# Hybrid decoder block: the first head pair's projections placed between the tiles of the input norm, and later weight loads held

## What was changed

The events of the first pair are ordered by groups of 512 tokens (q, k, v of group 1 with those of the meta tokens, then group 2, 3, 4) instead of all q, all k, all v. TensorE issues group 1 after the transposes of tile 6, group 2 after tile 10, group 3 after tile 14, and group 4 after tile 16; ScalarE evicts each group at the same place of its own order. The transposes use banks 0 and 1 instead of 6 and 7, which are now in the ring. GpSimd issues the first pair's weights, builds the two tap matrices, and issues the other loads later: the first GLU weights once tile 8 is scaled (`s_xn` at 9), the second pair's and the second GLU weights once `s_xn` is 16.

```diff
-    order = [(ev, -1) for ev in proj(0)]
+    order = [(("q", 0, cg) if kind == "q" else (kind, 0, g), -1) for cg in range(1, 5)
+             for kind, g in ([("k", 0), ("v", 0)] if cg == 1 else []) + [("q", cg), ("k", cg), ("v", cg)]]
...
+        def first_proj(cg):
+
+            return [e for e in ends_at[-1] if e["g"] == cg or (cg == 1 and e["g"] == 0)]
...
         # act_norm
-                    act.activation(out=uT[:, :, c0:c1], in_=bank_bf(6 + t % 2)[:, :, :rows_of(t)], func=AF.Copy).then_inc(s_utA, 1)
+                    act.activation(out=uT[:, :, c0:c1], in_=bank_bf(t % 2)[:, :, :rows_of(t)], func=AF.Copy).then_inc(s_utA, 1)
+                if t >= 6 and t % 4 == 2 or t == 16:
+                    for e in first_proj(t // 4):
+                        act_event(act, e)
...
         # dve_norm
-                    dve.tensor_copy(out=uT[:, :, c0:c1], in_=bank_bf(6 + t % 2)[:, :, :rows_of(t)]).then_inc(s_utD, 1)
+                    dve.tensor_copy(out=uT[:, :, c0:c1], in_=bank_bf(t % 2)[:, :, :rows_of(t)]).then_inc(s_utD, 1)
...
         # pe_norm
-                    tr = pe.transpose(bank_bf(6 + t % 2)[:, c, :r], xn[t % 4][:r, c * 128:(c + 1) * 128], ident[:r, :r])
+                    tr = pe.transpose(bank_bf(t % 2)[:, c, :r], xn[t % 4][:r, c * 128:(c + 1) * 128], ident[:r, :r])
                 tr.then_inc(s_tr, 1)
+                if t >= 6 and t % 4 == 2 or t == 16:
+                    cg = t // 4
+                    wait_uT(pe, range(4 * cg + 1))
+                    for en, part in pieces_at[-1]:
+                        if events[en] in first_proj(cg):
+                            pe_piece(pe, en, part)
...
         def pe_attention(pe):
             wait_uT(pe, range(17))
-            for en, part in pieces_at[-1]:
-                pe_piece(pe, en, part)
...
         def act_attention(act):
             ya = 0
             act.wait_ge(s_cpv, 16)
-            for e in ends_at[-1]:
-                act_event(act, e)
...
         def pool_attention(pool):
             pool_proj_weights(pool, 0)
             for c in range(2):
-                pool_glu_weights(pool, c)
+                pool_taps(pool, c)
+            pool.wait_ge(s_xn, 9)
+            pool_glu_weights(pool, 0)
+            pool.wait_ge(s_xn, 16)
             pool_proj_weights(pool, 1)
-            for c in range(2):
-                pool_taps(pool, c)
+            pool_glu_weights(pool, 1)
```

More of the change, by code:

```diff
@@ L342, in build_program, with ring, wait_ring, proj_done @@
         block = es.enter_context(nc.Block())
+        event_at = {(e["kind"], e["c"], e["g"]): e["n"] for e in events}
+        ends_at = {}
+        for e in events:
+            if e["kind"] != "st":
+                ends_at.setdefault(e["unit"], []).append(e)
+        pieces_at = {}
+        for unit, en, part in pieces:
+            pieces_at.setdefault(unit, []).append((en, part))
+        fa_after, fd_after, emptied = {}, {}, {}
+        na = nd = 0
+        for e in events:
+            if e["kind"] == "ga":
+                nd += 1
+                emptied[e["pos"]] = ("D", nd)
+            elif e["kind"] == "st":
+                nd += 2
+                emptied[e["pos"]] = emptied[e["pos"] + 1] = ("D", nd)
+            else:
+                for i in range(e["nb"]):
+                    na += 1
+                    emptied[e["pos"] + i] = ("A", na)
+            fa_after[e["n"]], fd_after[e["n"]] = na, nd
+        def ring(p):
+            return bank(5 + p % 3)
+        def wait_ring(pe, e):
+            for p in range(e["pos"], e["pos"] + e["nb"]):
+                if p >= 3:
+                    who, count = emptied[p - 3]
+                    pe.wait_ge(s_fa if who == "A" else s_fd, count)
+        def proj_done(fc):
+            return fa_after[event_at[("v", fc, 4)]]
+        def v_tiles(vg):
+            return [0] if vg == 0 else list(range(4 * vg - 3, 4 * vg + 1))
+        def first_proj(cg):
+            return [e for e in ends_at[-1] if e["g"] == cg or (cg == 1 and e["g"] == 0)]
         def wait_uT(e, tiles):
@@ L443, in build_program @@
         s_pc = sem("pc")
[L446 to L484, removed]
         def pe_piece(pe, en, part):
```

## The computation

```python
u = rms_norm(h, pre_mix_g)          # h: 16 meta tokens + 2048 tokens, 1024 channels
p = u @ w_in                        # GLU of the convolution, q, k, v, gates
y_conv = conformer_conv(p_glu, ...) # a * sigmoid(gate), 31 taps, layer norm, silu, matmul
y_attn = stick_breaking_attention(q, k, v) @ w_attn_out
mix = (g_conv * y_conv + g_attn * y_attn) @ w_o
h = h + rms_norm(mix, post_mix_g)
a, b = split(rms_norm(h, pre_ffn_g) @ w_ffn_in)
h = h + rms_norm((silu(a) * b) @ w_ffn_out, post_ffn_g)
```

## Where the time went without the edit

| | before |
|---|---|
| time, median of 3 (range) | 1967.49 us (1966.58 to 1967.84) |
| profiled execution, time | 1964.9 us |
| its span, slowest core | 1963.4 us (cores 1942.6 to 1963.4) |
| PE / DVE / ACT / POOL busy | 77% / 60% / 51% / 12% |
| mean granted clock, slowest core | 0.881 |

### Profiler output for the unedited kernel

How to read it: one execution, slowest core, us unless ns; L and a number is a source line. 1 busy time by engine, 2 the same in 40 slices (tenths; PEclk the granted TensorE clock), 3 DMA queues, 4 the chain that set the end, 5 groups by cost and what they waited for, 6 DMA issues and landing times.

```text
span 1963.4 us, 31405 instructions; the slowest of 8 cores (1942.6 to 1963.4 us)
## 1 busy us (share of the span) xinstructions
PE 1513.4 (77%) x9928; PEld 679.4 (35%) x10056; DVE 1180.9 (60%) x1500; ACT 1002.5 (51%) x1541; POOL 236.5 (12%) x332
## 2 busy tenths in 40 slices
PE   1787788777888788845432379999599899999998
PEld 1433334233333333421110134444244344444443
DVE  4398899898998989987779722222323233233212
ACT  4576667676766667768787512122334144143211
POOL 4001111101020110011232121110011000000000
PEclk9999889898998899965555589999799999999999
DMA  9297969687868587687677672451576343342231
GB/s 197 53 120 119 113 108 118 107 120 104 124 103 119 98 114 116 113 159 144 147 158 143 171 92 28 43 86 58 178 196 180 129 150 129 141 160 108 106 130 43
DMA packets 425744, 236.79 MB, mean 121 GB/s; under 512 B 375520, under 2 KB 400224, under 8 KB 417904
## 3 DMA queue, kind: packets, MB, share of 16 engines
q0 software_dynamic: 121840, 134.76, 33.4%
q1 hardware_dynamic: 303744, 100.02, 28.1%
HBM read 179.53 MB, written 34.60 MB: 109 GB/s over the span
## 4 chain that ended last, share of the span: by engine, by line
PE 41%; DVE 21%; DMA 15%; issue 11%; ACT 6%; SPq 4%; DVEq 1%; POOL 0%; ACTq 0%; POOLq 0%
DVE left L876 16%; PE pp L1175 13%; PE pp L994 11%; DMA attT<-att 8%; PE pp L1187 8%; PE pp L520 3%; DVE att L897 2%; PE pp L1149 2%; SPq L927 2%; DMA wsl<-wo_bf 2%; SPq L916 2%; DMA xt<-x 1%; DMA wsl<-wffin_bf 1%; DMA ls<-yc_d 1%; ACT nt L796 1%
## 5 line engine op out<-in xcount | busy, mean ns | idle before, releaser
L876 DVE TENSOR_TENSOR_SCAN left<-nt,left 128x513 bf16<-128x513 f32 x384 | 482.3, 1299 | 5.3 <-ACT nt L796 4.9
L799 ACT ACTIVATE tk<-pp 128x1024 bf16<-128x1024 f32 (+2 forms) x320 | 287.9, 900 | 207.4 <-DVE att L897 205.8
L796 ACT ACTIVATE nt<-pp 128x1024 f32<-128x1024 f32 (+2 forms) x320 | 289.7, 905 | 55.0 <-PE pp L743 24.8
L1175 PE MATMUL pp<-u2T,wsl 128*128 128x512 bf16 x1378 | 309.1, 380 | 10.6 <-DVE hT L1297 5.3
L739 PE MATMUL pp<-kp,qp 64*128 64x512 bf16 (+3 forms) x640 | 131.5, 405 | 154.0 <-ACT tk L799 135.5
L897 DVE TENSOR_TENSOR att<-tk,left 128x1024 bf16<-128x1024 bf16 (+2 forms) x320 | 200.0, 625 | 54.3 <-DMA attT<-att 54.3
L876 DVE TENSOR_TENSOR_SCAN left<-nt 128x129 bf16<-128x129 f32 (+3 forms) x256 | 197.4, 814 | 54.1 <-ACT nt L796 53.8
L1297 DVE TENSOR_TENSOR hT<-pp,sl 128x512 bf16<-128x512 f32 x88 | 60.3, 690 | 254.4 <-PE pp L1175 241.5
L1175 PEld LDWEIGHTS pp<-u2T,wsl 128*128 128x128 bf16 x1408 | 136.7, 98 | 177.3 <-issue 18.2
L1234 ACT ACTIVATE sl<-pp 128x512 f32<-128x512 f32 x88 | 52.2, 597 | 225.7 <-PE pp L1175 221.0
L1187 PE MATMUL pp<-wfo,hT 128*128 128x512 bf16 x690 | 151.8, 379 | 5.8 <-DVE hT L1297 5.1
(11 more groups left out here) (117 smaller groups left out, 1694.0 us busy)
## 6 DMA issues: line engine op xcount, KB each, us to landing
wsl<-wffin_bf POOLq DMA_DIRECT2D x44, 1024.0 KB, 5.4
wsl<-wo_bf POOLq DMA_DIRECT2D x16, 1024.0 KB, 6.6
wffin_bf<-w_ffn_in POOLq DMA_DIRECT2D x22, 512.0 KB, 7.6
xt<-x SPq DMA_DIRECT2D x16, 512.0 KB, 8.8
yc_d<-yst POOLq DMA_DIRECT2D x32, 256.0 KB, 4.0
ls<-yc_d POOLq DMA_DIRECT2D x32, 256.0 KB, 3.7
la<-yc_d POOLq DMA_DIRECT2D x32, 256.0 KB, 5.8
h<-x SPq DMA_DIRECT2D x16, 512.0 KB, 5.7
```

Of the source, the lines that this page charges most:

```text
L796: act.activation(out=nt[k % 3][:, :, 512 - w:512], in_=z[:, :, 512 - w:512], func=AF.Sigmoid, scale=-0.125).then_inc(s_nt, 2)
L799: act.activation(out=tk[k % 3][:, :, 512 - w:512], in_=z[:, :, 512 - w:512], func=AF.Sigmoid, scale=0.125).then_inc(s_tk, 1)
L876: dve.tensor_tensor_scan(out=left[:, par, i, hh, 513 - w:514][:, ::-1], data0=nt[k % 3][:, hh, 512 - w:513][:, ::-1], data1=nt[k % 3][:, h ...
L1175: mm = pe.matmul(bank(2 * r + k), w[:, kc, 256 * k + fi * 128:256 * k + (fi + 1) * 128], u2T[g % 2][:, kc, :], start=kc == 0, stop=kc == K ...
```

## Expected

The norm stage was taken as bound by the arrival of x, slowed by weight loads. First attention unit near 78 instead of 91 us, 13 us less: 1967.5 - 13 = 1954 us, range 1945 to 1962.

## Timing with the edit

The edit saved 0.53% of the run time.

| | before | changed |
|---|---|---|
| time, median (all executions) | 1967.66 us | 1959.34 us |
| ratio, 95% interval | | 0.9947 [0.9927, 0.9966] |
| profiled execution, time | 1964.9 us | 1961.87 us |
| its slowest core | 1963.4 us | 1960.3 us |
| first attention unit starts, mean of the 8 cores | 90.3 us | 78.3 us |

The medians take in one execution of the kernel before and two of the changed kernel in which one die ran at a lower clock and the time was 6 to 7% longer; the ratio leaves these out, and the medians without them are 1967.5 and 1956.5 us. The ratio makes about 10.4 us of gain. The last two rows are read from the same two profiled executions: the start moved by 12.0 us, and in this execution the rest became 5.6 us longer.

A forecast was written before the change was run, and what follows sets the result against it.

The forecast's parts named there:

- What held x: Norm stage: x tiles take 11.53 us to land because the weight loads' queue takes 38.6% of DMA engine time in 100 us.
- tile 6 transposed near 28 us instead of 38.5: Norm stage: with the weight queue freed, tile 6's transposes come near 28 us instead of 38.5.
- x landing in about 6 us: Norm's DMA: with the weight queue freed, x tiles land in about 6 us instead of 11.5.
- a period of 15 us: Projection groups between norm tiles: 7 us of heads, multiply, transposes plus 8 us per group; groups end near 37, 52, 67.
- 11 us behind the third group: End of the norm: tiles 15 and 16, their copies and the last group take 11 us; first unit near 78.
- The turns: ScalarE works in order and waits for a projection group after tiles 6, 10, 14, so groups and norm largely alternate.
- 6 us for them: TensorE: a group's 16 q and k matmuls cost about 6 us when it starts after a pause.
- The attention behind only shifts.: Attention after the first unit, bound by VectorE, keeps its length and only moves with the 13 us earlier start.
- The held weights: First attention units: later-issued weights arrive by then; the slow case had second pair and second convolution channel costing some 5 us.

## Afterwards

### Why the prediction was right in its time, and which steps missed

The forecast was 1954 us, 13 us under the kernel before; measured were 1959.34 us as the median of all executions and a ratio of 0.9947 [0.9927, 0.9966], some 10.4 us, and on a second chip 0.9943, 11.2 us.

**Main cause.** The attention starts earlier: at 78.3 us instead of 90.3 (means of the cores), 76.8 us on the second chip. The norm itself became longer, its last copy starting at 69.6 us instead of 64.0, but from there to the first unit only 8.7 us pass instead of 26.3, since three of the four groups of projections are done by then. It takes both parts of the change. With the projections moved alone the start came 2.6 us earlier (ratio 0.9986 [0.9969, 1.0003]), with the loads held alone 1.4 us (0.9978 [0.9957, 0.9998]), and with both 12.0 to 13.5 us (0.9947 and 0.9943). Each part removes what keeps the other from paying. Without held loads, x keeps ScalarE waiting ahead of the first group (9.81 us at tile 4 and 5.54 us at tile 8, core 3), where no projection covers it. Without groups between the tiles, the GLU loads let go after tile 8 meet the x tiles that follow, and the wait returns at tile 13 (4.74 us on core 3, 3.7 to 5.3 us on the eight cores); with the groups there, no core waits for x after tile 4, as x lands while ScalarE waits for TensorE anyway.

**What held x.** The forecast said that x was slow because weight loads shared the DMA engines with it. That step is confirmed. With the projections behind the norm as before, and all seven later loads held until the norm was over, x landed in 4.7 us instead of 7.4 (median on core 3, 20 to 60 us), the norm's last copy started at 54.9 us instead of 64.0, the first unit at 81.1 us instead of 90.3, and the ratio was 0.9953 on a third chip. That kernel also builds the tap matrices earlier, which frees VectorE; the kernel that builds them just as early but lets the first loads go after tile 8 had its first unit at 88.9 us, so 7.8 us hang on when the loads are let go. So most of the change's gain is to be had from GpSimd's order alone, if the loads are held to the end. The Trainium skill, DMA: Bandwidth & Descriptors, section Queues, rings and completion order, says that each DMA engine goes round the queues that have work for it, packet by packet; the two landing times beside weight-queue shares of 49.7% and 11.0% agree with that.

**The step that missed: tile 6 transposed near 28 us instead of 38.5.** Both numbers are off. The 38.5 us is a misreading; on the profiled core of the kernel before, these are the transposes of tiles 6 and 7:

```profile
34.38 1.01 PE L415 MATMUL pp<-ident,xn 128*128 128x128 bf16 x8 [0.51 <-DVE xn L395]
...
37.50 1.01 PE L415 MATMUL pp<-ident,xn 128*128 128x128 bf16 x8 [2.11 <-DVE uT L405]
```

Tile 6 was through at 35.4 us (35.9 in the mean of the cores). In the changed kernel it was through at 33.7 us on the slowest core and 33.1 us in the mean: 2.8 us earlier, where 10.5 were forecast. The forecast had x landing in about 6 us. Later tiles did better (4.7 us in the median from 20 to 60 us), but the first held tile, tile 4, still needed 9.1 us (issued at 15.43 us, taken up at 24.56 us on the slowest core), and ScalarE waited 6.12 us for it, after 9.10 us in the kernel before. From 8 to 26 us the weight queue still took 49.5% of the engines' time on that core, with the first pair's three the only ones of the ten weight loads issued. That these three hold tile 4 is likely but not shown, as no run moved them.

**Luck: a period of 15 us, and 11 us behind the third group.** On the slowest core the first group ended 5.6 us later than forecast (42.6 us for 37), but the first three groups ended 13.7 and 14.6 us apart; on the second chip 13.8 and 13.9. Between two groups lay 6.0 and 6.4 us of heads, scaling and transposes, for 7 forecast, and a group took 7.7 and 8.3 us from its first matmul to the end of its last eviction, for 8. From the end of the third group to the first unit 9.3 us passed for 11 forecast. So 1.7 us were won back in the periods and 1.7 us in the last leg, and the first unit came at 80.1 us on that core for 78 forecast, and at 78.3 us in the mean. That the start agrees so well is the luck of errors that cancel.

**The turns are real.** The forecast said that the groups and the norm of the tiles take turns on ScalarE. With the heads of two tiles made before ScalarE waits for the evictions, the groups ended 10.6 and 7.6 us apart, the first unit started at 71.7 us, and the ratio was 0.9921 [0.9890, 0.9952]. The order of ScalarE, not x, set the period of the changed kernel. A shorter pause also left TensorE faster: a group's 16 q and k matmuls took 3.6 us there instead of 5.3 and 5.0, which is 1.6 and 1.4 us of what the two periods lost. The forecast had allowed 6 us for them, because the group starts after a pause.

**"The attention behind only shifts."** This holds where the clock was alike. On the second chip the change's mean remainder after the first unit was 1861.0 us, beside 1863.5 us of before and 1857.2 to 1860.0 us of the other kernels without a 0.81 stretch. It did not hold in the first profiled execution, with 1869.1 us, 8.1 us more than the same kernel on the second chip. That execution has the granted clock at 0.81 on every core for 136 to 149 us; there TensorE's 512-column projection matmuls between 80 and 140 us have a median of 435 ns on core 3, and 379 ns without it, and the first pair of heads took 122.4 us instead of 118.7 (from the first unit to VectorE's last product of the pair, means of the cores). That the lower clock costs those 3.7 us is read from two executions of one kernel, on two chips; the other 4.4 us lie behind the first pair, in part still inside the stretch, and their cause stays open. The Trainium skill, TensorE: Matmul & The Clock Gate, section Seeing it yourself, describes a peak-current limiter that takes a die to 13/16 of its clock once three of its cores run dense matmuls. The level agrees (0.81). The execution before ran all eight cores through the same matmuls and shows none of it.

**The held weights.** TensorE waited for no weight at the first units, as forecast: on the slowest core the GLU matmuls follow the first unit at once (80.4 us) and those of the next pair begin at 84.3 us without a wait, although their weights were issued only at 64.3 us.

### What to carry to other kernels

A load that is issued early because its buffer is free is not free itself: beside the stream that the next stage waits for, seven early weight loads cost this kernel 9 us, and the cure was an order of issue. Hold such loads until the stream is through, or let them go only where the stream has cover; a hold that ends halfway moves the collision to a later tile. When matmuls are put between the tiles of another stage, look at the in-order engine that serves both: work for the next tiles placed ahead of its wait for the matmuls brought the start another 5.1 us forward here, though with four executions its worth in time (0.9921 beside 0.9943) isn't clear of the noise.

### What the runs showed of the hardware

- The record of the granted clock does not tell the whole pace: in the first group the record says 1.00 from 33 to 45 us, and the 16 q and k matmuls took 5.23 us all the same, where the fourth group on the second chip took 3.61.
- While GpSimd built the tap matrices, VectorE's scaling of a 128x1024 tile took up to 4.5 us; without them it took 1.28 us.
- The share of busy DMA time hid the change altogether: 38.6% for the weight queue over the first 100 us before, 39.7% after. Only the tile at which ScalarE waits, and the landing time of x in a window, show what moved.
